# Side products of a token mix moved to other places among the steps of a triangular inverse

## The chip, the cores and the metric

The kernel runs on one core of a Trainium2 chip. The metric is the device time of one execution in microseconds (us), the median of the runs shown. Five engines work side by side, each through its own queue in order: TensorE (PE, its weight loads PEld), VectorE (DVE), ScalarE (ACT), GpSimd (POOL) and SyncE (SP), which issues most transfers. They wait for each other by semaphores: a `wait_ge` at the head of an engine's queue holds everything behind it.

## The reference, cut to what matters

One layer of a decoder trunk on 1024 tokens of 1024 channels. A normed input is projected; three token mixers run in parallel (an RWKV-7 time mix, a chunkwise mLSTM, a sliding-window attention); each mixer's output is projected and multiplied by a sigmoid gate per channel; the sum is projected out, and a mixture of 32 experts follows.

```
g_a, g_b, g_c = split(sigmoid(gate_logits), 3)
merged = g_a * (y_a @ w_br_a) + g_b * (y_b @ w_br_b) + g_c * (y_c @ w_br_c)
```

and inside the time mix, per token and head, with S a 64x64 state:

```
sa = S @ av_t
S = S * w_t + outer(sa, bv_t) + outer(v_t, k_t)
y_t = S @ r_t
```

The kernel does not step through tokens. It takes the recurrence in eight chunks of 128 tokens: within a chunk the dependence of the tokens on each other is a lower triangular 128x128 matrix per head, whose inverse is formed; the state is carried from chunk to chunk.

## The kernel before, in words

The program goes through projections, attention, mLSTM, the time mix, the merge of the three branches, the output projection with the router, and the experts. The change touches the time mix alone: the function `tmix` of TensorE's queue and the helper `side` that it calls.

**A chunk of the time mix.** `scores(c)` transposes the chunk's operands and multiplies them (L1250 and after; it waits for a_abkr, VectorE's operands). VectorE masks the four heads' products (L2306), GpSimd cuts them into levels (a_lo, L807), and VectorE starts the inverse a_T and its transpose a_Tt (L2317 to L2324). Then the inverse is built in steps q = 1 to 6. In each, TensorE multiplies a level by a_T (the burst called A1 here, which signals a_A1), ScalarE copies it out (L1822, L1823), TensorE multiplies it with a_Tt (the burst P2, which signals a_P2), and VectorE adds the result to a_T (L2330, L2331) and transposes it into a_Tt (L2334, L2336). A burst of the first steps is eight products of 64x64. After step 6 come Z, WU, the state products GS, and the outputs Y; then the scores of the next chunk. The previous chunk's output is turned by two transposes (`y_turned`, L1266) near a chunk's start; for chunk 0 it is the mLSTM's last output.

**The side products.** Between these steps TensorE works on the gates of two other mixers' branches, in 16 units, two a chunk. A unit holds 28 products of 128x128 by 256 columns, `gate_product(u, p, k)`, in seven groups p of four, and six branch products of 512 columns of the unit before, `branch(u - 1, k)`. A chunk has 80 slots, j = 0 to 79, unit 2c in the first 40 and 2c + 1 in the last 40. In a unit's 40 slots the first 28 are the gate products in order, and of the last 12 every other one is a branch product: slots 28, 30, 32, 34, 36, 38 of the first half, 68 to 78 of the second. The other six are empty, and unit 0 has no branch products. `side(c, j0, j1)` puts the slots of a stretch where it is called. On TensorE each product is two instructions.

**What sets the order.** It is written by hand, and each engine keeps its own. The side products use PSUM banks 6 and 7 in turn, so some of them wait until a bank was read:
- the first branch product (slot 28) waits for g_sum, count u + 2 of its unit u. VectorE gives it in `product_sums` (L2287, L2288), which for unit 2c stands behind the sum and the transposes of step q = 1, and for 2c + 1 in step 6.
- the first product of a unit (slot 0 and slot 40) waits for m_prod of the unit two before, from unit 2 on. VectorE gives it in `gated_half` (L2300), which for unit 2c - 1 stands in step q = 2 (first half) and q = 3 (second half), the first behind `middles` of the next chunk (L2175 to L2178, not in chunk 7). Slots 8 and 48 wait for the second half.
- later groups of a unit wait for g_out (copies by ScalarE) and s_made (sums of weights by GpSimd).

ScalarE's first copy of the second unit's last group, and the copy that Y waits for (a_sg), come behind WU in its queue. SyncE loads each unit's weights as its predecessor's groups finish. Behind the mix the merge follows, and the loads of the first experts' weights wait for it.

Of the kernel before, what the change touches and what calls it, by code (L numbers as in the profile page):

```python
# [21 lines left out]
def hybrid_block(nc, I, out, dram):  # L22
# [6 lines left out]
    with ctx:  # L29
# [13 lines left out]
        def sem(name):  # L43
            name = again.get(name, (name,))[0]
            if name not in sems:
                sems[name] = ctx.enter_context(nc.semaphore(name))
            return sems[name]
# [185 lines left out]
        def other(h, b):  # L233
            return halves[1 - halves.index(b)] if h >= 2 else b
# [658 lines left out]
        def _(pe):  # L893
# [342 lines left out]

            def side(c, j0, j1):

                for j in range(2 * j0, 2 * j1):
                    u, r = 2 * c + j // 40, j % 40  # L1240
                    if r < 28:
                        gate_product(u, r // 4, r % 4)
                    elif u and r % 2 == 0:
                        branch(u - 1, (r - 28) // 2)
# [18 lines left out]
            def y_turned(c):  # L1263
                pe.wait_ge(sem("mix_y"), NT + c + 1)
                for p in range(2):
                    ins = E.transpose(PS[0][:, ts(p, P)], a_y[:, 2 * p:2 * p + 2, :].rearrange("p a n -> p (a n)"), ident)  # L1266
                ins.then_inc(sem("mix_yT"), 1)

            def tmix(c, first=False):
                side(c, 0, 4)  # L1270
                if c:
                    pe.wait_ge(sem("a_tok"), c + 1)
                    y_turned(c - 1)
                else:
                    mlstm_turned(NT - 1)
                side(c, 4, 8)

                for q in range(1, 7):
                    side(c, 4 + 4 * q, 6 + 4 * q)
                    if q < 6:  # L1280
                        pe.wait_ge(sem("a_lo"), 12 * c + 2 * q + 2)
                    pe.wait_ge(sem("a_T"), 6 * c + q)
                    for h in (0, 2, 1, 3):
                        if q == 6:
                            ins = mm(PS[2][halves[1], ts(h, N)], a_sm[halves[0], h, 0, halves[1]], a_T[halves[0], h, :])
                            continue
                        for b in halves:
                            ins = mm(PS[5 if h >= 2 else 2][other(h, b), ts(h, N)], a_lo[q][b, h, :], a_T[b, h, :])
                    ins.then_inc(sem("a_A1"), 1)
                    side(c, 6 + 4 * q, 8 + 4 * q)  # L1290
                    pe.wait_ge(sem("a_A1s"), 6 * c + q)
                    pe.wait_ge(sem("a_Tt"), 7 * c + q)
                    if q == 6:
                        for h in range(H):
                            ins = mm(PS[4][halves[0], ts(h, N)], a_A1[halves[1], h, :], a_full[halves[1], h, halves[1]])
                        ins.then_inc(sem("a_Pt"), 1)
                        continue
                    for h in (0, 2, 1, 3):
                        for b in halves[0:1 if q == 5 else 2]:
                            o = other(h, b)  # L1300
                            ins = mm(PS[0 if h >= 2 else 3][b, ts(h, N)], a_Tt[o, h, :], a_A1[o, h, :])
                    ins.then_inc(sem("a_P2"), 1)
                    if q == 5:
                        for h in (0, 2, 1, 3):
                            for b in halves[::-1]:
                                o = other(h, b)
                                ins = mm(PS[5 if h >= 2 else 4][b, ts(h, N)], a_A1[o, h, :], a_Tt[o, h, :])
                        ins.then_inc(sem("a_Pt"), 1)

                pe.wait_ge(sem("a_tok"), c + 1)  # L1310
                for h in range(H):
                    ins = mm(PS[5][:, ts(h, N)], a_sm[:, h, 2, :], a_tok[:, 2, ts(h, N)])
                ins.then_inc(sem("a_Z"), 1)

                pe.wait_ge(sem("a_rk"), c + 1)
                pe.wait_ge(sem("a_sg"), 2 * c + 1)
                pe.wait_ge(sem("mix_done"), 2 * NT + c)
                for p in range(2):
                    mm(PS[0][:, ds(256 + 2 * p, 2)], a_rk[:, p, :], hd2)
                mm(PS[1][:, 256:512], a_sg, g2s).then_inc(sem("a_gb"), 1)  # L1320
                pe.wait_ge(sem("a_Zs"), c + 1)
                pe.wait_ge(sem("a_Tt"), 7 * c + 7)
                for h in range(H):
                    ins = mm(PS[2][:, ts(h, P)], a_full[:, h, :], a_AZ[:, h, :])
                ins.then_inc(sem("a_WU"), 1)
                side(c, 32, 34)
                pe.wait_ge(sem("a_WUs"), c + 1)
                for h in range(H):
                    a, p = h % 2, h // 2
                    rows = slice(64 * a, 64 * a + 64)  # L1330
                    mm(PS[3][rows, ts(p, P)], a_WU[:, h, 0:N], a_sm[:, h, 1, :])
                    ins = mm(PS[4][rows, ts(p, N)], a_WU[:, h, 0:N], a_tok[:, 0, ts(h, N)])
                for h in range(H):
                    a, p = h % 2, h // 2
                    rows = slice(64 * a, 64 * a + 64)
                    mm(PS[5][rows, ds(256 + 64 * p, N)], a_tok[:, 1, ts(h, N)], a_tok[:, 2, ts(h, N)], True, False)
                    ins = mm(PS[5][rows, ds(256 + 64 * p, N)], a_tok[:, 0, ts(h, N)], a_WU[:, h, N:P], False, True)
                ins.then_inc(sem("a_GS"), 1)
                side(c, 34, 36)
                pe.wait_ge(sem("a_Qs"), c + 1)  # L1340
                pe.wait_ge(sem("a_sg"), 2 * c + 2)
                if not first:
                    pe.wait_ge(sem("a_state"), c)

                for h in range(H):
                    o = PS[1][:, ts(h, N)]
                    mm(o, a_sm[:, h, 3, :], a_tok[:, 2, ts(h, N)], True, False)
                    mm(o, a_sm[:, h, 1, :], a_WU[:, h, N:P], False, True)
                for p in range(2):
                    for a, rows in enumerate(halves):  # L1350
                        mm(PS[3 + a][:, ts(p, N)], a_wr[rows, p, :], a_st[rows, p, :])
                for p in range(2):
                    for a, rows in enumerate(halves):
                        ins = mm(PS[3 + a][rows, ts(2 + p, N)], a_qs[rows, p, :], a_st[rows, p, :])
                ins.then_inc(sem("a_Y"), 1)
                side(c, 36, 40)
                if c < NT - 1:
                    scores(c + 1)
            pe.wait_ge(sem("a_prep"), 1)
# [1324 lines left out]
```

## Time and profile before

| | us |
|---|---|
| median of 3 runs | 1787.52 |
| lowest, highest | 1787.31, 1788.84 |
| the profiled execution's own time | 1786.76 |
| its span | 1785.0 |
| TensorE busy | 1651.8 |
| VectorE busy | 1072.8 |
| ScalarE busy | 464.0 |
| GpSimd busy | 371.3 |

The span is what the hardware profiler saw of one execution, from its first to its last instruction; the execution's own time is a little longer. The rows further below are of that execution. In a row of the timeline stand the start, the length, the engine, the line, the operation, the tile written and those read, the shapes and the number of instructions merged into it, and in brackets the idle time before it with the engine and line that ended it. Nearly all matmuls are recorded at L326, which is the helper `mm`; they are told apart by their shapes and times. The ends of matmuls are modelled. PEclk is the clock granted to TensorE as a share of full speed.

### The profile page before, as it was taken

To read this page: it belongs to the slowest core of one execution; us is meant where nothing else is said; L and a number is where in the kernel's file an instruction comes from. 1 tells how busy PE (TensorE), PEld (TensorE's weight loads), DVE (VectorE), ACT (ScalarE), POOL (GpSimd) and SP (SyncE) were. 2 spreads that over 40 slices of the span, in tenths; PEclk is the share of its full clock that TensorE was granted. 3 is DMA by queue.
4 is the path that set the end of the run, shared out by engine and by line. 5 is a ranking of instruction groups with operands and counts; after the bars stand their busy time and mean duration, and the time that the engine had idled before them with its cause. 6 is when DMAs were issued, how large, how long until landed. Compare 5 with 4: busy or idle time off the path is not lost.

```text
span 1785.0 us, 36515 instructions
## 1 busy us (share of the span) xinstructions
PE 1651.8 (93%) x15177; PEld 1007.9 (56%) x15177; DVE 1072.8 (60%) x2485; ACT 464.0 (26%) x1104; POOL 371.3 (21%) x471
## 2 busy tenths in 40 slices
PE   5999999999999899999999999987999999999990
PEld 3455444454444667767667645554777676555550
DVE  2486516555766365654665435555777877776754
ACT  5120323333444233322223221112222122112110
POOL 3030000000223564455554351010000000000003
PEclk9999999999999999999999999998999999999995
DMA  9377229000312512142122186488899999999997
GB/s 349 119 255 260 71 73 307 24 24 24 106 59 95 163 43 57 44 147 57 46 59 59 59 318 238 152 283 362 331 423 427 427 427 426 429 427 426 427 419 296
DMA packets 137660, 389.99 MB, mean 218 GB/s; under 512 B 13882, under 2 KB 83432, under 8 KB 124300
## 3 DMA queue, kind: packets, MB, share of 16 engines
q1 hardware_dynamic: 113744, 304.72, 45.0%
q10 hardware_dynamic: 15708, 54.73, 8.3%
q0 software_dynamic: 8112, 29.23, 4.5%
q8 instruction: 63, 1.03, 0.2%
q14 instruction: 33, 0.27, 0.0%
HBM read 335.29 MB, written 66.08 MB: 225 GB/s over the span
## 4 chain that ended last, share of the span: by engine, by line
PE 64%; DMA 16%; DVE 12%; SPq 3%; issue 2%; POOL 2%; ACT 1%; ACTq 0%; POOLq 0%; DVEq 0%
PE bank L326 63%; DMA arena<-in_w_e_out 11%; SPq L450 2%; DMA arena<-in_w_in 2%; DMA x_slots<-arena,ints 1%; DVE arena L2182 1%; DVE arena L2306 1%; POOL arena L887 1%; DMA arena<-y_slots,ints 1%; DVE arena L2319 1%; PE bank L1073 1%; DVE arena L2364 1%; POOL arena L807 1%; SPq L408 1%; DVE arena L2300 1%
## 5 line engine op out<-in xcount | busy, mean ns | idle before, releaser
L326 PE MATMUL bank<-arena 128*32 128x256 f32 (+11 forms) x14798 | 1608.5, 381 | 56.5 <-DVE arena L2324 6.3
L326 PEld LDWEIGHTS bank<-arena 128*32 128x32 f32 (+4 forms) x14798 | 963.1, 133 | 674.8 <-issue 442.1
L2576 DVE STREAM_TRANSPOSE arena<-arena 32x256 f32<-32x256 f32 x372 | 161.9, 435 | 5.6
L2586 DVE STREAM_TRANSPOSE arena<-arena 32x128 f32<-32x128 f32 x384 | 157.7, 411 | 4.8
L887 POOL DMA_INDIRECT arena<-y_slots,ints x16 | 17.2, 1078 | 544.0 <-DMA y_slots<-arena 538.9
L1899 ACT ACTIVATE arena<-bank 128x128 f32<-128x128 f32 x96 | 19.7, 278 | 396.3 <-PE bank L326 396.3
L2567 DVE TENSOR_TENSOR arena<-bank,arena 128x512 f32<-128x512 f32 x64 | 35.4, 557 | 101.4 <-PE bank L326 101.4
L1891 ACT ACTIVATE arena<-arena 128x96 f32<-128x96 f32 x248 | 92.1, 461 | 5.2 <-DVE arena L2576 5.2
L807 POOL TENSOR_TENSOR arena<-arena 64x256 f32<-64x256 f32 x96 | 70.2, 731 | 92.3 <-DVE arena L2306 85.5
L2330 DVE TENSOR_TENSOR arena<-arena,bank 128x128 f32<-128x128 f32 (+1 forms) x40 | 11.4, 285 | 95.9 <-PE bank L326 95.9
L2061 DVE RECIPROCAL arena<-arena 128x512 f32<-128x512 f32 x10 | 33.5, 3348 | 31.9 <-ACT arena L1609 31.9
L1789 ACT ACTIVATE arena<-bank 128x512 f32<-128x512 f32 (+1 forms) x48 | 25.2, 525 | 75.9 <-PE bank L326 75.8
L2028 DVE SCALAR_TENSOR_TENSOR arena<-arena 128x512 f32<-128x512 f32 x56 | 42.1, 752 | 2.0
L853 POOL DMA_INDIRECT x_slots<-arena,ints x16 | 15.7, 979 | 119.3 <-DVE ints L2456 116.8
L2558 DVE TENSOR_TENSOR arena<-arena,bank 128x128 f32<-128x128 f32 x96 | 21.8, 282 | 28.1 <-ACT arena L1899 26.7
L1822 ACT ACTIVATE arena<-bank 128x128 f32<-128x128 f32 x40 | 11.1, 278 | 101.3 <-PE bank L326 101.0
L2139 DVE SCALAR_TENSOR_TENSOR arena<-arena,bank 128x256 f32<-128x256 f32 x64 | 21.9, 414 | 25.1 <-PE bank L326 25.1
L1858 ACT ACTIVATE arena<-arena 128x1024 f32<-128x1024 f32 x8 | 8.5, 1057 | 107.0 <-DVE arena L2475 107.0
L688 POOL DMA_DIRECT2D y_slots<-arena x21 | 16.4, 1605 | 93.1 <-PE bank L326 58.9
L1688 ACT ACTIVATE arena<-bank 128x512 f32<-128x512 f32 x16 | 9.6, 598 | 93.5 <-PE bank L326 93.5
L697 POOL COPY arena<-arena 128x256 f32<-128x256 f32 x8 | 3.2, 399 | 144.5 <-DVE arena L2123 102.3
L743 POOL TENSOR_TENSOR arena<-arena 128x512 f32<-128x512 f32 x8 | 11.1, 1389 | 103.7 <-ACT arena L1744 103.7
(352 smaller groups left out, 1302.7 us busy)
## 6 DMA issues: line engine op xcount, KB each, us to landing
arena<-in_w_e_in SPq DMA_DIRECT2D x64, 2048.0 KB, 22.9
arena<-in_w_e_out SPq DMA_DIRECT2D x32, 2048.0 KB, 23.7
arena<-in_w_ada SPq DMA_DIRECT2D x12, 2048.0 KB, 12.5
arena<-in_w_in SPq DMA_DIRECT2D x48, 512.0 KB, 4.5
arena<-x_slots ACTq DMA_DIRECT2D x32, 512.0 KB, 10.3
y_slots<-arena ACTq DMA_DIRECT2D x32, 288.0 KB, 9.3
y_slots<-arena POOLq DMA_DIRECT2D x21, 384.0 KB, 18.2
arena<-in_w_in SPq DMA_DIRECT2D x3, 2048.0 KB, 24.3
```

The lines of the kernel that those rows point to most:

```text
L326: return nc.tensor.matmul(o, l, r, start=start, stop=stop)
L450: sp.dma_start(tb_d[h:h + 1, :, ts(slot, 1024)].rearrange("o p (k n) -> p (o k) n", k=4), HT[:, k:k + 4, ds(512 * h + 256 * q, 256)]).then ...
L807: G.tensor_tensor(a_lo[q][b], a_sm[b, :, 0, b], lvl[b, q, b].unsqueeze(1).to_broadcast([N, H, N]), ALU.mult).then_inc(sem("a_lo"), 1)
L887: pool.indirect_dma_start(out=f_y[t % 4][k], out_offset=None, in_=yslot_d, in_offset=bass.IndirectOffsetOnAxis(ap=ix[:, t:t + 1], axis=0))\
L1789: A.activation(dst, src, ACT.Copy).then_inc(sem("g_out"), 1)
L1891: ins = A.activation(e_xT[s][:, k, :], e_xT[s][:, k, :], ACT.Identity, scale=sc2e[:, k:k + 1], bias=sh2e[:, k:k + 1])
L2028: ins = STT(acc, w[:, k, :], cond[:, k:k + 1], acc, ALU.mult, ALU.add)
L2061: link(V.reciprocal(c_rs[half], c_rs[half]))
L2139: ins = STT(c_sc[:, 2 * i + a, :], dist[:, 1 if c else 0, :], -slope, PS[2 + 2 * a + i // 2][:, ts(i % 2, 2 * P)], ALU.mult, ALU.add)
L2567: TT(e_y[s][:, cols], PS[5 + u][:, 0:(512, 256)[u]], gt2[:, cols], ALU.mult).then_inc(sem("y_out"), 1)
L2576: ins = V.transpose(e_xT[s][ts(b, QT), :, ts(t, QT)], rows[:, :, b, :])
L2586: ins = V.transpose(hT[ts(q, QT), :, ts(t, QT)], e_h[ts(c, QT), r, :].rearrange("p (n k) -> p k n", k=4))
```

## The change

`side` now counts in single slots instead of pairs, and `tmix` takes the stretches from two tables. Numbered in single slots, what stands ahead of each step is (the slots already issued when the step comes):

| step | before | after |
|---|---|---|
| y_turned (chunks 1 to 7) | 8 | 12 |
| A1, P2 of q = 1 | 20, 24 | 25, 28 |
| A1, P2 of q = 2 | 28, 32 | 32, 36 |
| A1, P2 of q = 3 | 36, 40 | 40, 43 |
| A1, P2 of q = 4 | 44, 48 | 46, 49 |
| A1, P2 of q = 5 | 52, 56 | 52, 55 |
| A1 of q = 6, the last step's product | 60, 64 | 58, 61 |
| behind WU, behind GS, behind Y | 68, 72, 80 | 65, 70, 80 |

In chunk 0 the turning stands behind slot 8 in both. The products themselves, their waits, and the other engines' queues are the same; lines behind the change move up by one.

```
             def side(c, j0, j1):
-                for j in range(2 * j0, 2 * j1):
+                for j in range(j0, j1):
...
             def tmix(c, first=False):
-                side(c, 0, 4)
+                before, between = (12 if c else 8, 28, 36, 43, 49, 55, 61), (25, 32, 40, 46, 52, 58)
+                side(c, 0, before[0])
...
-                side(c, 4, 8)
-
                 for q in range(1, 7):
-                    side(c, 4 + 4 * q, 6 + 4 * q)
+                    side(c, before[q - 1], between[q - 1])
...
-                    side(c, 6 + 4 * q, 8 + 4 * q)
+                    side(c, between[q - 1], before[q])
...
-                side(c, 32, 34)
+                side(c, 61, 65)
...
-                side(c, 34, 36)
+                side(c, 65, 70)
...
-                side(c, 36, 40)
+                side(c, 70, 80)
```

In the rows of order that follow, arena is on-chip memory, bank a PSUM bank, and x8 eight products in a row. Some semaphores are named by what they served before: c_nm is g_sum, row the branch weights' arrival, b_conv is s_made, b_silu is g_out, fill_w and c_rs are the arrival of a unit's weights and token blocks, vecs_T of the last token blocks, and fill_wb that of the branch weights of the second kind.

TensorE in chunk 1, from the P2 burst of step 1 on, before:

```order
L326 MATMUL bank<-arena 64x64 [waits a_Tt,a_A1s]
L326 MATMUL bank<-arena 64x64 x7
L326 MATMUL bank<-arena 128x256 [waits b_conv,b_silu,vecs_T]
L326 MATMUL bank<-arena 128x256 x3
L326 MATMUL bank<-arena 64x64 [waits a_T,a_lo]
L326 MATMUL bank<-arena 64x64 x7
L326 MATMUL bank<-arena 128x512 [waits c_nm,row]
L326 MATMUL bank<-arena 128x512
```

The same place on TensorE after:

```order
L326 MATMUL bank<-arena 64x64 [waits a_Tt,a_A1s]
L326 MATMUL bank<-arena 64x64 x7
L326 MATMUL bank<-arena 128x512 [waits c_nm,row]
L326 MATMUL bank<-arena 128x512
L326 MATMUL bank<-arena 64x64 [waits a_T,a_lo]
L326 MATMUL bank<-arena 64x64 x7
```

The four products ahead of the A1 burst of step 2 are gone from here (they stand ahead of the P2 burst and of the first A1 burst), and the branch products that wait for g_sum moved from behind that A1 burst to ahead of it.

TensorE in chunk 1, from the A1 burst of step 3 on, before:

```order
L326 MATMUL bank<-arena 64x64 [waits a_T,a_lo]
L326 MATMUL bank<-arena 64x64 x7
L326 MATMUL bank<-arena 128x512 [waits b_silu,fill_wb]
L326 MATMUL bank<-arena 128x512
L326 MATMUL bank<-arena 64x64 [waits a_Tt,a_A1s]
L326 MATMUL bank<-arena 64x64 x7
L326 MATMUL bank<-arena 128x256 [waits m_prod,fill_w,c_rs]
L326 MATMUL bank<-arena 128x256 x3
```

The same step on TensorE after:

```order
L326 MATMUL bank<-arena 128x512 [waits b_silu,fill_wb]
L326 MATMUL bank<-arena 128x512
L326 MATMUL bank<-arena 64x64 [waits a_T,a_lo]
L326 MATMUL bank<-arena 64x64 x7
L326 MATMUL bank<-arena 128x256 [waits m_prod,fill_w,c_rs]
L326 MATMUL bank<-arena 128x256 x2
L326 MATMUL bank<-arena 64x64 [waits a_Tt,a_A1s]
L326 MATMUL bank<-arena 64x64 x7
```

The last two branch products moved ahead of the A1 burst, and the second unit's first product, which waits for m_prod, from behind the P2 burst to ahead of it.

TensorE around the turning of the last chunk's output, from the last transpose of the scores to the first A1 burst, before (the first row's sixteen are eight products of the scores and eight slots):

```order
L1253 MATMUL bank<-arena 128x128
L326 MATMUL bank<-arena 128x256 x16
L1266 MATMUL bank<-arena 128x128 x2
L326 MATMUL bank<-arena 128x256 x12
L326 MATMUL bank<-arena 64x64 x8
```

The same on TensorE after:

```order
L1253 MATMUL bank<-arena 128x128
L326 MATMUL bank<-arena 128x256 x20
L1266 MATMUL bank<-arena 128x128 x2
L326 MATMUL bank<-arena 128x256 x13
L326 MATMUL bank<-arena 64x64 x8
```

Four more slots stand ahead of the turning and one more behind it.

## Rows read from the trace of the kernel before

**Rows 1.** The page's head: span, and TensorE's busy time, share and instructions.
```profile
span 1785.0 us, 36515 instructions
PE 1651.8 (93%) x15177; PEld 1007.9 (56%) x15177; DVE 1072.8 (60%) x2485; ACT 464.0 (26%) x1104; POOL 371.3 (21%) x471
```
**Rows 2.** Stretch of one chunk: length; PE, PEld, DVE, ACT, POOL busy; PEclk; DMA.
```profile
697.64:752.44 54.80, 52.88 (x434) 38.32 (x433) 31.97 (x82) 15.96 (x37) 28.80 (x33) 1.00 0.21 54
```
**Rows 3.** TensorE's waits in that chunk: who waited for whom; total, times, longest.
```profile
PE bank L326 <- DVE arena L2324: 0.9, 1, 0.9
PE bank L1250 <- DVE arena L2191: 0.7, 1, 0.7
PE bank L326 <- DVE arena L2288: 0.3, 1, 0.3
```
**Rows 4.** Chain of waits through that chunk: start, length, what.
```profile
697.72 2.40 DVE arena L2306 x4
...
704.69 2.82 PE bank L326 x40
...
709.50 0.43 DVE arena L2288
...
752.52 2.40 DVE arena L2306 x4
```
**Rows 5.** Timeline of VectorE in that chunk.
```profile
709.50 0.42 DVE L2288 TENSOR_TENSOR arena<-arena,bank 128x256 f32<-128x256 f32 x1
...
712.48 0.29 DVE L2330 TENSOR_TENSOR arena<-arena,bank 128x128 f32<-128x128 f32 x1 [2.56 <-PE bank L326]
...
713.98 0.43 DVE L2175 TENSOR_SCALAR arena<-arena 128x2 f32<-128x2 f32 x1
...
716.23 0.68 DVE L2300 TENSOR_TENSOR arena<-arena,bank 128x512 f32<-128x512 f32 x1
...
718.59 0.69 DVE L2300 TENSOR_TENSOR arena<-arena,bank 128x512 f32<-128x512 f32 x1
```
**Rows 6.** Timeline of TensorE in that chunk, pieces between its bursts.
```profile
707.40 1.99 PE L326 MATMUL bank<-arena 128*128 128x256 f32 x8
709.33 0.46 PE L326 MATMUL bank<-arena 64*64 64x64 f32 x16
710.06 1.96 PE L326 MATMUL bank<-arena 128*128 128x512 f32 x4 [0.28 <-DVE arena L2288]
...
714.25 0.46 PE L326 MATMUL bank<-arena 64*64 64x64 f32 x16
714.64 1.98 PE L326 MATMUL bank<-arena 128*128 128x512 f32 x4
...
717.06 1.97 PE L326 MATMUL bank<-arena 128*128 128x256 f32 x8
...
749.47 3.72 PE L326 MATMUL bank<-arena 128*128 128x256 f32 x16
```
**Rows 7.** Stretches of TensorE's idle time and what followed, columns as in rows 2.
```profile
271.82:274.25 2.43, 0.00 (x0) 0.00 (x0) 1.57 (x3) 2.43 (x11) 0.00 (x0) 1.00 0.99 357
274.53:277.93 3.40, 3.19 (x16) 2.79 (x15) 1.57 (x3) 1.53 (x3) 0.00 (x0) 0.50 0.97 337
...
582.38:585.13 2.75, 0.00 (x0) 0.00 (x0) 1.75 (x3) 0.00 (x0) 1.41 (x2) 1.00 1.08 433
585.15:591.95 6.80, 5.85 (x14) 4.69 (x15) 1.41 (x3) 0.00 (x0) 6.33 (x7) 0.50 0.99 389
...
1019.74:1021.44 1.70, 0.00 (x0) 0.00 (x1) 1.63 (x3) 0.00 (x0) 0.84 (x1) 1.00 0.75 205
1021.44:1025.00 3.56, 3.56 (x9) 1.65 (x10) 3.05 (x9) 1.53 (x3) 0.57 (x2) 1.00 0.98 344
1732.98:1735.42 2.44, 0.00 (x0) 0.00 (x0) 2.26 (x6) 0.00 (x0) 0.00 (x0) 1.00 1.03 411
1735.44:1738.84 3.40, 3.38 (x32) 1.79 (x36) 0.00 (x0) 0.00 (x0) 0.00 (x0) 0.50 1.02 406
```

## The prediction

> **What bounds the kernel now.** I read the page first, then the waits of TensorE inside one chunk of the mix, then the chain of waits through that chunk, then the instructions of VectorE and TensorE around each wait, and last the granted clock beside TensorE's longest idle stretches. The page gives the span, 1785.0 us, and TensorE busy for 93% of it [rows 1]. The change touches the mix alone, eight chunks alike but for the first and last. A chunk takes 54.80 us: VectorE's first row of a chunk stands at 697.72 and again at 752.52 [rows 4]. In those 54.80 us TensorE is busy for 52.88 [rows 2], and three waits make up nearly all of the rest: 0.90 us ahead of the first A1 burst (for the turned a_T), 0.71 ahead of the scores' transposes (for VectorE's operands), 0.28 for VectorE's L2288 [rows 3]. In the chain of waits VectorE leads up to 704.69, then TensorE through the inverse, with one return to VectorE, L2288 at 709.50 [rows 4]; behind the state products VectorE leads again into the next chunk. There TensorE has side products to do meanwhile and idles only for those 0.71 and 0.90, so it is nearly the bound in that part and fully the bound in the inverse. It does the same work after the change; a chunk then lasts as long as before, less what its waits lose, plus what new waits cost. The whole question is which waits there are.
>
> **What goes.** Between the scores and the first A1 burst now stand 25 slots of side products instead of 20. Eight slots take 3.72 us (x16, two instructions a product) [rows 6], 0.46 a slot with the tail, so five take over 2 us and the wait of 0.90 us is covered. TensorE is then over 1 us late there against VectorE, which also covers the 0.4 us by which Y comes later (three products of 0.46 and one of 512 columns, 0.98 or half of 1.96 [rows 6], stand ahead of it instead of two of 512). Ahead of the scores stand five 512-column products instead of four, 0.86 to 0.98 us more, against a wait of 0.71: that goes too, and the scores' lateness is hidden, since they are done by 749.47 [rows 6] and VectorE takes them up at 752.52 [rows 4]. The wait of 0.28 for L2288 is replaced by the one below. An idle time counts from the modelled end of a matmul, which hangs over: a burst at 714.25 lets the next product start at 714.64, 0.39 later, so after the burst at 709.33 the product could have started at 709.72, and it started at 710.06 [rows 6]; 0.34 were lost where the wait shows 0.28. With 0.07 for each, what goes is 0.90 + 0.71 + 0.28 + 0.21 = 2.10 us a chunk.
>
> **The first new wait.** Slot 28 is the first 512-column branch product of the unit before. It writes bank 6 and waits for g_sum, which VectorE gives in L2287 and L2288 after reading that bank. VectorE does this once per chunk behind the first P2 burst: sum, transposes, then the two lines. Before, four products and the second A1 burst lay between, and still 0.34 us were lost. Now slot 28 stands directly behind the P2 burst. What TensorE started there before started at 707.40; the release came at 710.06 [rows 6], right behind L2288 of 709.50 plus 0.42 [rows 5]. VectorE's order is unchanged and it waits for that P2 burst, so nothing brings the release nearer: the wait is 710.06 - 707.40 = 2.66 us. Behind it in TensorE's queue stands the second A1 burst, for which all of the inverse waits, so none of it is hidden.
>
> **The second new wait.** Slot 40 is the first product of the chunk's second unit. It waits for m_prod from L2300, by which VectorE frees bank 6. That line stands behind the second P2 burst, the sum, the transposes and the next chunk's middles. Before, slot 40 stood behind the third P2 burst and was released the moment it came: L2300 runs from 716.23 for 0.68, the product starts at 717.06 [rows 5, 6]. Now it stands ahead of that burst, behind the third A1 burst. Slots 36 and 38 and the A1 burst follow the second P2 as before (the A1 at 714.25), so slot 40 comes up at 714.64 and waits to 717.06: 2.42 us [rows 6]. The third P2 burst is queued behind it. Counted from the second P2, VectorE's path from 712.48 to the end of L2300 is the same [rows 5]. In the last chunk the middles are missing; they take from 713.98 to 716.23 [rows 5], 2.25 us, so 0.17 is left. In chunk 0 neither wait exists: unit 0 has no branch products, and unit 1 asks for no m_prod.
>
> Next in line would be slot 48, which waits for the second L2300, done at 718.59 + 0.69 = 719.28, 2.2 us after the restart of 717.06 [rows 5, 6]. From the third P2 to slot 48 stand five products and an A1 burst, about 5 x 0.46 + 0.39 = 2.7. It holds, and costs at most 0.3. A possible 0.1 at Y, whose gate copy on ScalarE now comes behind later products, I also leave out. Both together bound the sum from above by 0.4 a chunk.
>
> **The sum without the clock.** Chunks 1 to 6: 2.66 + 2.42 - 2.10 = +2.98 each, 17.9. Chunk 7: 2.66 + 0.17 - 2.10 = +0.7. Chunk 0: three slots fewer stand ahead of its state products (65 against 68), and three more behind those of chunk 7; -1.3 and +1.3. Together +18.6. Everything after hangs on the end of the mix: the experts' first weights are asked for behind the merge. So it all arrives at the end.
>
> **The clock.** In a steady chunk TensorE now has no idle stretch above 0.9 us, and the granted clock is 1.00 [rows 2, 3]. The new gaps, counted as the profile does, are 2.66 and 2.42 less 0.07, 2.59 and 2.35. After the idle stretch of 2.43 us from 271.82 the clock was at 0.50 (1.2 GHz instead of 2.4) for the 3.40 us shown, after 2.44 idle from 1732.98 again, after that from 582.38 for 6.80; after 1.70 us from 1019.74 it stayed at 1.00 [rows 7]. So 2.59 lies inside what lowered it and 2.35 between. A dip of 3.40 us at half speed leaves 1.7 us of work undone, and TensorE is the bound in that stretch, so it costs 1.7. Bounds: none in 13 waits (0), or all (13 x 1.7 = 22.1). I take one a chunk for the seven first waits, 11.9: they are the ones inside the seen range, and of the second kind I take none, to balance first waits that may escape because dense work stands close on both sides.
>
> The Trainium skill, "TensorE: Matmul & The Clock Gate", section "HAM oscillation — how this bites in real kernels", advises only against idle gaps longer than either of these. By that rule there is no dip and the sum stays at +18.6. The trace differs: 2.43 us was enough [rows 7], so I give that rule a rival's chance.
>
> The profiled execution took 1786.76 us, 1.76 more than its span. 1786.76 + 18.6 + 11.9 = 1817.3; the median shown lies 0.76 above that execution, so the forecast is **1818**, slower.
>
> **Rivals.**
> Stalls without dips (three at most): 1787.5 + 18.6 = 1806, up to 1811. For it: the new waits are shorter than 582.38's, with dense work around; against it: rows 7. 22%.
> Every wait dips: 1787.5 + 18.6 + 22.1 = 1828. For it: 2.35 is close to 2.43. 12%.
> One of the two waits does not bite, say m_prod because TensorE arrives late enough: chunks 1 to 6 then gain 2.66 - 2.10 = 0.56 each, with 0.7 in chunk 7, +4: 1792. Against it: both releases hang on the same P2 bursts as TensorE. 4%.
> Faster: neither bites, and the filled waits stay won, 2.10 in seven chunks: -14.7, 1773. One mechanism: VectorE gives g_sum and m_prod by the time slots 28 and 40 come up. It decides from the point where L2288 ends 2.66 us and L2300 2.42 us nearer to their P2 bursts; the order on VectorE does not allow it. 4%.
> The moved products change nothing that ends last: 1787.5. It would need VectorE to be the bound of the inverse, and it idles there. 2%.
>
> **How the numbers follow.** The forecast, stalls and about half of them with a dip (four to ten), has 56%, by itself 1813 to 1824. The range reaches down to the case without dips and up to that with all: 1804 to 1829; left out are about one in ten below and little above. A measurement of this kernel can tell 0.2%, about 3.6 us, from no change: faster 0.04, same 0.02, slower 0.94.
>
> **What would show it.** In a chunk of the changed kernel, TensorE's waits should list VectorE's L2287 (L2288 before, a line up) at 2.6 us and L2299 (L2300) at 2.3 once each, no wait for a_T or the operands, and a chunk of 57.8 us, or 59.5 with a dip. Stretches of granted clock 0.50 should follow the first of these waits; none at all means 1806. If the waits for the sums are absent or under 1 us, or the chunk is shorter than 54.80, the forecast is wrong in its core.

## The result and the profile after

The changed kernel takes 1810.16 us (median of 4 executions, 1805.32 to 1812.73) where the kernel before takes 1787.41 (1785.94 to 1788.84): 22.75 us slower. The ratio on record is 1.0122, 95% interval 1.0108 to 1.0137 (the two medians alone give 1.0127). The forecast was 1818, its range 1804 to 1829. The profiled execution of after took 1810.84 us, 24.1 more than that of before; the readings below are of these two.

The page of after, its head (answers to [rows 1]):

```profile
span 1809.1 us, 36515 instructions
...
PE 1662.2 (92%) x15177; PEld 1012.7 (56%) x15177; DVE 1066.2 (59%) x2485; ACT 464.4 (26%) x1104; POOL 371.5 (21%) x471
```

The same instructions, and TensorE is busy for 10.4 us more: that is not more work but the same work at a lower clock, 7.4 us of it in the eight chunks and most of the rest behind them. The other 13.7 us of the span are idle time.

The chunks in a row, after: each stretch from VectorE's first row of a chunk (L2305) to that of the next, with the columns of [rows 2]; the last one ends where TensorE's wait behind the mix begins.

```profile
580.84:639.75 58.91, 52.51 (x441) 40.24 (x438) 29.20 (x78) 16.37 (x37) 31.12 (x33) 0.97 0.39 128
639.75:698.24 58.49, 54.44 (x434) 38.69 (x433) 30.62 (x81) 16.02 (x37) 28.85 (x33) 0.97 0.19 50
698.24:756.71 58.47, 54.38 (x434) 38.80 (x433) 30.67 (x82) 16.02 (x37) 28.84 (x33) 0.97 0.19 51
756.71:815.13 58.42, 54.14 (x433) 38.77 (x433) 30.84 (x81) 16.01 (x37) 28.80 (x33) 0.97 0.38 113
815.13:874.04 58.91, 54.34 (x433) 39.26 (x433) 31.15 (x81) 15.95 (x37) 28.84 (x33) 0.97 0.19 50
874.04:931.37 57.33, 52.75 (x433) 38.27 (x433) 31.14 (x81) 16.02 (x37) 28.81 (x33) 1.00 0.19 51
931.37:990.28 58.91, 54.35 (x434) 39.22 (x433) 31.14 (x82) 15.96 (x37) 28.82 (x33) 0.97 0.19 50
990.28:1041.71 51.43, 48.73 (x396) 33.87 (x395) 20.73 (x58) 10.55 (x24) 23.41 (x28) 0.97 0.11 30
```

The same for before: chunk 0, chunks 1 to 6 together, chunk 7.

```profile
581.64:642.84 61.20, 54.09 (x442) 41.34 (x439) 30.56 (x79) 16.39 (x37) 31.07 (x33) 0.94 0.38 123
642.84:971.64 328.80, 317.24 (x2594) 229.88 (x2593) 191.78 (x481) 95.75 (x217) 172.69 (x198) 1.00 0.24 65
971.64:1019.74 48.10, 46.92 (x396) 33.36 (x394) 20.07 (x58) 10.50 (x24) 23.24 (x28) 1.00 0.12 32
```

Chunks 1 to 6 took 350.53 us instead of 328.80, +21.73. Chunk 0 is 2.29 shorter, chunk 7 3.33 longer, what stands ahead of the mix took 0.80 less and what stands behind it 2.13 more: 24.10 together. One chunk of after, that from 874.04, has a PEclk of 1.00. It took 57.33, 2.53 more than a chunk of before, and TensorE's busy time in it is that of before (52.75 against 52.88): this is the change without the clock. The other five of the six are 1.1 to 1.6 us longer than it, at a PEclk of 0.97.

TensorE's waits in the chunk from 874.04, after (answers to [rows 3]):

```profile
PE bank L326 <- DVE arena L2287: 2.6, 1, 2.6
PE bank L326 <- DVE arena L2299: 2.0, 1, 2.0
```

The old three are gone and two new ones stand there, both for VectorE. The timeline of VectorE in that chunk, after (answers to [rows 5]):

```profile
886.75 0.42 DVE L2287 TENSOR_TENSOR arena<-arena,bank 128x256 f32<-128x256 f32 x1
892.04 0.29 DVE L2329 TENSOR_TENSOR arena<-arena,bank 128x128 f32<-128x128 f32 x1 [4.87 <-PE bank L326]
...
893.54 0.53 DVE L2174 TENSOR_SCALAR arena<-arena 128x2 f32<-128x2 f32 x1
893.99 0.16 DVE L2175 TENSOR_SCALAR arena<-arena 128x2 f32<-128x2 f32 x1
894.06 1.23 DVE L2176 TENSOR_TENSOR arena<-arena 128x2 f32<-128x2 f32 x1
895.33 0.16 DVE L2177 TENSOR_TENSOR arena<-arena 128x2 f32<-128x2 f32 x1
895.43 0.69 DVE L2299 TENSOR_TENSOR arena<-arena,bank 128x512 f32<-128x512 f32 x1
```

TensorE in the same place, after (answers to [rows 6]):

```profile
887.32 6.96 PE L326 MATMUL bank<-arena 128*128 128x512 f32 x60 [2.59 <-DVE arena L2287]
896.27 3.81 PE L326 MATMUL bank<-arena 128*128 128x256 f32 x44 [1.99 <-DVE arena L2299]
```

TensorE starts 0.15 us behind the end of L2287, and again 0.15 behind that of L2299: both releases work as read, with the inverse queued behind.

Four of these idle stretches in after and what followed each (columns as in [rows 7]): the first wait with a low clock behind it and without, the second wait with and without.

```profile
650.49:653.08 2.59, 0.00 (x1) 0.03 (x1) 2.25 (x7) 0.03 (x1) 2.38 (x4) 1.00 0.00 0
653.33:656.74 3.41, 3.41 (x12) 0.91 (x15) 0.00 (x0) 0.00 (x0) 3.33 (x6) 0.50 0.00 0
884.73:887.32 2.59, 0.00 (x1) 0.03 (x1) 2.25 (x7) 0.02 (x1) 2.38 (x4) 1.00 0.01 3
887.32:890.70 3.38, 3.38 (x23) 1.60 (x24) 0.00 (x0) 0.45 (x2) 3.30 (x5) 1.00 0.02 5
951.62:953.59 1.97, 0.00 (x0) 0.03 (x1) 1.79 (x3) 0.45 (x2) 1.89 (x2) 1.00 0.28 82
953.70:957.12 3.42, 3.42 (x23) 2.27 (x24) 0.03 (x1) 0.00 (x0) 0.24 (x1) 0.50 0.02 5
894.27:896.26 1.99, 0.01 (x1) 0.02 (x1) 1.82 (x3) 0.45 (x2) 1.91 (x2) 1.00 0.25 72
896.27:899.68 3.41, 3.41 (x32) 2.47 (x34) 1.36 (x5) 0.00 (x0) 0.35 (x1) 1.00 0.00 0
```

In chunks 1 to 7 of that execution there are six such dips to 0.50 (1.2 GHz), each 3.41 us long: four at first waits (from 653, 711, 769 and 1005 us on) and two behind second waits (838 and 954). Those from 711 and 769 set in 0.2 and 0.6 us before the wait was over, the one from 1005 came 1.3 us after it. The waits they belong to are seven first waits of 2.59 us and six second waits (three of 1.97 to 1.99, in chunks whose first wait had no dip; three of 1.5 to 1.7, in chunks whose first wait had one).

### The profile page after: what moved, and what is told of

It is laid out like the page before. It is cut to its first block, busy times and chain, and to the rows that moved or that the text cites. A ratio compares the mean times of both kernels' runs of the same rounds, so it can differ in the third digit from the quotient of the medians.

```text
span 1809.1 us, 36515 instructions
## 1 busy us (share of the span) xinstructions
PE 1662.2 (92%) x15177; PEld 1012.7 (56%) x15177; DVE 1066.2 (59%) x2485; ACT 464.4 (26%) x1104; POOL 371.5 (21%) x471
## 3 DMA queue, kind: packets, MB, share of 16 engines
q8 instruction: 63, 1.03, 0.2%
## 4 chain that ended last, share of the span: by engine, by line
PE 74%; DMA 13%; DVE 6%; SPq 2%; issue 2%; POOL 1%; ACT 1%; ACTq 0%; POOLq 0%; DVEq 0%
PE bank L326 72%; DMA arena<-in_w_e_out 9%; SPq L450 2%; DMA x_slots<-arena,ints 1%; POOL arena L887 1%; DMA arena<-in_w_ada 1%; DMA arena<-y_slots,ints 1%; PE bank L1073 1%; DMA arena<-in_w_in 1%; DVE arena L2585 0%; DVE arena L2335 0%; DVE arena L2060 0%; PE bank L1389 0%; DMA arena<-token_blocks 0%; DMA arena<-in_kn_g_c 0%
## 5 line engine op out<-in xcount | busy, mean ns | idle before, releaser
L326 PE MATMUL bank<-arena 128*32 128x256 f32 (+10 forms) x14798 | 1619.8, 382 | 74.7 <-DVE arena L2287 18.1
L326 PEld LDWEIGHTS bank<-arena 128*32 128x32 f32 (+3 forms) x14798 | 966.9, 134 | 700.4 <-issue 481.1
L2329 DVE TENSOR_TENSOR arena<-arena,bank 128x128 f32<-128x128 f32 (+1 forms) x40 | 11.4, 286 | 125.6 <-PE bank L326 125.5
L781 POOL TENSOR_TENSOR arena<-arena 128x256 f32<-128x256 f32 x16 | 11.6, 724 | 110.0 <-DVE arena L2287 110.0
```

The costliest lines, as they stand in the source:

```text
L326: return nc.tensor.matmul(o, l, r, start=start, stop=stop)
```

## The experiments

Theory: the two new waits for VectorE are the whole loss, partly as idle time, partly as clock; the filled waits are a gain that shows once the two are gone. Rivals: the early or the late part of the table costs by itself (side products ahead of the steps of the inverse make the inverse late); the lower clock has another cause than the waits. The kernel before ran beside each group, at 1787.89 us for the first four, 1789.02 for the next four and 1787.15 for the last four; ratios are to these.

### The first release earlier

VectorE's sums for slot 28 stand ahead of its own wait for the first P2 burst:

```
+                    if q == 1:
+                        product_sums(2 * c)
                     (wait for the P2 burst of step q, sum, transposes)
-                    if q == 1:
-                        product_sums(2 * c)
```

> The changed kernel with one edit on VectorE: the sums that give g_sum for a chunk's first unit stand ahead of the wait for the first P2 burst instead of behind the transposes that follow it. Two-waits theory: the first wait (2.66 us a chunk) is gone with its share of the clock's dips, the second stays at about 2; a chunk is 52.7 + 2.1 = 54.8 to 55, the time 1786 to 1791 us. Late-inverse rival (the loss comes from the first A1 burst standing behind 25 slots, whatever TensorE waits for): no change, about 1810.

Measured: 1789.61 us (10 executions), ratio 1.0006 (0.9993 to 1.0019). TensorE's waits in the chunk from 696.56:

```profile
PE bank L326 <- DVE arena L2299: 2.1, 1, 2.1
```

The first wait is gone; the second stands at 2.04 to 2.09, and chunks without a dip took 54.81, as before: one wait of some 2.1 cancels what was gained. There is one dip in chunks 1 to 7. So the first wait and its clock cost 1.0122 - 1.0006, or some 21 us; it is by far the larger part.

### The second release earlier

`gated_half` ahead of `middles` in step 2, so that VectorE frees bank 6 before the next chunk's small operands:

```
-                    if q == 2 and c < NT - 1:
-                        middles(c + 1)
                     (gated_half for q = 2 and 3)
+                    if q == 2 and c < NT - 1:
+                        middles(c + 1)
```

> The changed kernel with one edit on VectorE: in step 2 the first gated half, which gives m_prod, stands ahead of the next chunk's middles instead of behind them. Two-waits theory: the second wait is 0.1 us or less, the first stays at 2.66 with its dips; a chunk is about 55.4 without a dip, the time 1791 to 1800 us. Late-inverse rival: about 1810.

Measured: 1799.71 us, ratio 1.0059 (1.0038 to 1.0080). Two chunks of it, with and without a dip, and in the columns of [rows 2]:

```profile
697.99:755.04 57.05, 54.36 (x433) 38.81 (x433) 30.46 (x82) 16.04 (x37) 28.87 (x33) 0.97 0.19 52
755.04:810.49 55.45, 52.76 (x433) 38.28 (x433) 31.64 (x82) 16.07 (x37) 28.88 (x33) 1.00 0.40 119
```

The second wait is gone, the seven first ones stand at 2.59, and four of them have a dip. TensorE's busy time is 1.60 longer in the chunk with a dip, and so is the chunk: that is the price of one where nothing behind it takes part of it back.

### Both releases earlier

> The changed kernel with both edits on VectorE. Two-waits theory: neither wait is left, and the waits of 0.90, 0.71 and 0.28 us of the kernel before are filled too; a chunk is 52.7 to 53, no dip of the clock in the mix, the time 1772 to 1776 us, faster than both kernels. Late-inverse rival: about 1810; if the two waits are replaced by others of VectorE's or ScalarE's, 1780 to 1790.

Measured, with both edits: 1776.26 us, ratio 0.9927 (0.9904 to 0.9949). A chunk of it:

```profile
697.80:750.63 52.83, 52.73 (x433) 38.26 (x433) 31.65 (x82) 16.07 (x37) 28.82 (x33) 1.00 0.21 56
```

TensorE idles for 0.1 us of it. The table, with both edits, is then 1.97 us a chunk faster than before, and the rival that side products ahead of the inverse make it late falls. No dip stands in chunks 1 to 7, but the expectation of none in the mix was missed in chunk 0, which has 6.8 us at half clock (further below).

The same two edits in the kernel before, with the old places:

> The kernel before with both edits on VectorE, as a control. Two-waits theory: only the wait of 0.28 us goes, 0.34 us a chunk, 1784 to 1786 us. If the edits on VectorE bring time by themselves, whatever the order of the side products: 1775 or less.

Measured: 1785.92 us (10 executions), ratio 0.9991 (0.9977 to 1.0005), chunks of 54.42: the edits by themselves take 0.38 a chunk, the wait for L2288, and leave the 0.9 and 0.7 of [rows 3].

### The two parts of the table alone

Only the late places (from the P2 burst of step 5 on), the early ones as before:

```
-                before, between = (12 if c else 8, 28, 36, 43, 49, 55, 61), (25, 32, 40, 46, 52, 58)
+                before, between = (8, 24, 32, 40, 48, 55, 61), (20, 28, 36, 44, 52, 58)
```

> The late part of the change alone: the places of before up to the P2 burst of step 5 (8; 20, 24; 28, 32; 36, 40; 44, 48; 52), then those of the change (55; 58, 61; 65, 70, 80). Two-waits theory: no new wait, the wait for the scores' operands (0.71) is filled by the extra branch product, and about half of the 0.90 ahead of the first A1 burst; the 0.28 for the sums stays; about 1.3 us a chunk less, 1777 to 1780 us. Late-inverse rival: within 2 us of before, since the inverse starts as it did.

Measured: 1782.86 us, ratio 0.9970 (0.9956 to 0.9984), chunks of 53.98. TensorE's waits in the chunk from 695.78 of it:

```profile
PE bank L326 <- DVE arena L2323: 0.8, 1, 0.8
PE bank L326 <- DVE arena L2287: 0.3, 1, 0.3
```

The 0.71 ahead of the scores is gone and nothing new has come: 0.82 a chunk is the gain of the late part. The time is above the 1777 to 1780 expected: half of the 0.90 ahead of the first A1 burst should have gone too, and 0.82 of it is still there.

Only the early places (up to the A1 burst of step 5), the late ones as before:

```
-                before, between = (12 if c else 8, 28, 36, 43, 49, 55, 61), (25, 32, 40, 46, 52, 58)
+                before, between = (12 if c else 8, 28, 36, 43, 49, 56, 64), (25, 32, 40, 46, 52, 60)
...
-                side(c, 61, 65)
+                side(c, before[6], 68)
...
-                side(c, 65, 70)
+                side(c, 68, 72)
...
-                side(c, 70, 80)
+                side(c, 72, 80)
```

> The early part of the change alone: the places of the change up to step 5 (12; 25, 28; 32, 36; 40, 43; 46, 49; 52), then those of before (56; 60, 64; 68, 72, 80). Two-waits theory: both new waits as in the change, and the scores' wait of 0.71 stays, which the change fills: 0.8 us a chunk more than the change, 1812 to 1820 us. If the change's late part were what costs time: below 1805.

Measured: 1818.46 us, ratio 1.0166 (1.0145 to 1.0187). TensorE's waits in the chunk from 880.63, one without a dip, 58.20 us long:

```profile
PE bank L326 <- DVE arena L2287: 2.6, 1, 2.6
PE bank L326 <- DVE arena L2299: 2.1, 1, 2.1
PE bank L1250 <- DVE arena L2190: 0.7, 1, 0.7
```

The early part makes both new waits, and the 0.7 is back. 58.20 is 0.87 more than after's 57.33. All of the loss comes with the early part.

The late part together with both edits on VectorE:

> The late part of the table alone (chunk 53.99 us, ratio 0.997) with both moves on VectorE. If the early part of the table has a gain of its own once its waits are gone (the kernel with both moves has chunks of 52.83; the moves alone in the kernel before gave 0.38 a chunk): 53.5 to 53.7 us a chunk, ratio 0.995 to 0.9965. Rival, the moves on VectorE and the late part make the whole gain and the early part has none: 52.8 to 53.0 us a chunk, ratio 0.992 to 0.993.

Measured: 1780.82 us, ratio 0.9965 (0.9954 to 0.9977), chunks of 53.56. Against 52.83 with the whole table, the early part has a gain of its own, 0.73 a chunk, once its waits are gone. The rival falls.

### Is it the waits that lower the clock?

Products of unused values, which start at once, in the two places where TensorE stood idle in after, in chunks 1 to 7:

```
+                    if q == 2 and c:
+                        for _ in range(5):
+                            mm(PS[2][:, 0:256], ident, g2s)
                     side(c, before[q - 1], between[q - 1])
...
+                    if q == 3 and c:
+                        for _ in range(4):
+                            mm(PS[3][:, 0:256], ident, g2s)
                     side(c, between[q - 1], before[q])
```

> The changed kernel with TensorE kept at work while it waits: five products of a constant with g2s ahead of slot 28 and four ahead of slot 40, in chunks 1 to 7, into PSUM regions that the next burst overwrites; no result changes. Both waits end when they ended. Clock theory: no stretch of granted clock 0.50 follows a wait in the mix, each dip that goes gives 1.7 us, the time 1799 to 1803 us. Rival, the dips lie beside other waits and cost nothing: 1808 to 1813, or more if the added products make the waits longer.

Measured: 1807.42 us (1803.69 to 1813.36), ratio 1.0112 (1.0091 to 1.0133), outside the 1799 to 1803 of the clock theory and 0.6 short of the rival's range. The medians do not decide between them, as the interval overlaps that of after (1.0108 to 1.0137). A chunk of its profiled execution, which was the fastest of the four (1803.69):

```profile
695.97:753.34 57.37, 57.02 (x451) 41.52 (x451) 31.19 (x81) 16.02 (x37) 28.86 (x33) 1.00 0.19 51
```

In the trace the theory holds: TensorE is busy throughout, no dip stands between 280 and 1044 us, and all of chunks 1 to 6 took 57.36 to 57.39, after's 57.33 with nothing added. The expectation was wrong in two points: it forgot that the four products stand in the last chunk too, where there is no second wait (from its first row of VectorE to the wait behind the mix, chunk 7 took 51.44 us, against 49.86 in the next kernel, which lacks them: 1.6), and it took the clock's part in the median too high. By medians it stands 18.4 us above before; less the 1.6 this leaves 16.8 for the waits as such, and so some 6 of after's 22.75 for the clock, a rough figure with intervals that overlap so. Where the three other executions of this kernel lost their 3 to 10 us is not shown, as only one has a trace. A cleaner form followed: the kernel with the second release earlier ("GatedHalf moved" in the expectation), which has first waits alone, with five such products (a gap of 0.2 is left) and with two:

> The kernel with GatedHalf moved (first wait of 2.59 us stays, second is gone: chunks of 55.44 us without a dip of the clock, 57.03 with one, a dip in 4 of 7 chunks), with five products of unused values (the identity by a tile of the sums' source, into a bank that is overwritten) ahead of slot 28 in chunks 1 to 7; they leave some 0.23 us of the gap. Clock theory: the dips come from TensorE's standing still; all chunks 55.4 to 55.5 us, no dip between 600 and 1000 us, 4 times 1.6 = 6 us below the kernel with GatedHalf moved, 1.0025 times the kernel before (1791 to 1794 where before is 1787.9). Rival, the dips come from something else in these stretches (the banks, GpSimd's work, the hour of the program): 3 to 5 dips as before, ratio 1.005 to 1.007 (1798 to 1801).

Measured: 1793.77 us, ratio 1.0040 (1.0027 to 1.0053); all chunks from 1 to 6 took 55.43 to 55.50, and there is no dip between 593 and 1200 us.

> The same with two products of unused values in place of five: the gap at the first wait is some 1.65 us long instead of 2.59, and the chunk ends at the same time as with none. If the clock falls with any wait of this place: 3 to 5 dips, ratio to the kernel before 1.005 to 1.007. If a shorter gap spares the clock: 0 to 1 dip, chunks 55.4 to 55.5 us, ratio 1.0025 to 1.0035. In between (2 dips, 1.004) a gap of this length falls like the gaps near 2.0 us of the changed kernel, where 2 of 6 had a dip.

Measured: 1793.63 us, ratio 1.0035 (1.0022 to 1.0049); again 55.45 to 55.49 and no dip from 594 to 1037 us. One of its seven gaps and what followed:

```profile
711.28:712.81 1.53, 0.00 (x0) 0.03 (x1) 1.30 (x4) 0.00 (x0) 1.40 (x3) 1.00 0.00 0
712.81:716.20 3.39, 3.39 (x23) 1.61 (x24) 0.00 (x0) 0.45 (x2) 3.31 (x5) 1.00 0.00 0
```

The place in the program and the work of the other engines are the same as without the products, and the dips are gone: in these profiles TensorE's idle time is their cause. Gaps of 2.59 us gave four dips in seven, gaps of 1.53 none in seven. In the profiles chunks 1 to 6 took 339.16 us with the four dips and 332.77 without, 6.4 less, 1.6 a dip. The ratios differ by 0.0019, 3.4 us, less than those 6, with intervals that overlap: how many dips the other executions had is not recorded.

### Why the second wait was shorter than forecast

The second wait measured 1.99, not 2.35, since the four lines of `middles` took 1.89 us instead of 2.25. In before, two of them and GpSimd's instructions beside them:

```profile
714.39 0.69 DVE L2177 TENSOR_TENSOR arena<-arena 128x2 f32<-128x2 f32 x1
715.12 1.19 DVE L2178 TENSOR_TENSOR arena<-arena 128x2 f32<-128x2 f32 x1
```

```profile
714.34 0.72 POOL L786 TENSOR_TENSOR arena<-arena 128x256 f32<-128x256 f32 x1
715.03 1.27 POOL L770 TENSOR_TENSOR arena<-arena 128x512 f32<-128x512 f32 x1
```

L2177 ends at 715.08 and L786 at 715.06; L2178 at 716.31 and L770 at 716.30. GpSimd in after, to be held against VectorE's rows above:

```profile
892.78 1.27 POOL L772 TENSOR_TENSOR arena<-arena 128x512 f32<-128x512 f32 x1
894.00 1.27 POOL L773 TENSOR_TENSOR arena<-arena 128x512 f32<-128x512 f32 x1
895.35 1.27 POOL L775 TENSOR_TENSOR arena<-arena 128x512 f32<-128x512 f32 x1
```

L2176 began 0.06 behind L773 and ended with it (895.29 and 895.27); L2177, which began just ahead of L775, took 0.16. So each of these small instructions of VectorE that came behind a running one of GpSimd lasted until that one ended. Not every instruction of VectorE is held so: the sum L2329 at 892.04, which reads a PSUM bank, took 0.29 beside a GpSimd instruction, as without one. The test holds GpSimd's sums back until VectorE is through:

```
+                if c:
+                    pool.wait_ge(sem("m_prod"), 2 * (2 * c - 1) + 1)
                 weight_sums(2 * c + 1)
```

> The changed kernel with one wait more on GpSimd: the weight sums for a chunk's second unit begin only when the first gated half is done, so that no GpSimd instruction runs beside VectorE's middles. Collision theory (two of the middles' four small operations stretch until a GpSimd instruction ends): the middles take about 0.5 us instead of 1.4 to 1.9, the second wait falls from 2 to about 0.6, the time 1798 to 1804 us. Rival (the middles are slow by themselves): no change, 1808 to 1812, or more if the later weight sums hold up TensorE.

Measured: 1805.45 us, ratio 1.0087 (1.0070 to 1.0104), 1.5 above what the theory expected, in a group in which before took 1.6 more than in the first comparison. VectorE in the chunk from 869.81 of it, the last of the four lines and the release (lines two further than in after):

```profile
889.65 0.16 DVE L2179 TENSOR_TENSOR arena<-arena 128x2 f32<-128x2 f32 x1
889.76 0.69 DVE L2301 TENSOR_TENSOR arena<-arena,bank 128x512 f32<-128x512 f32 x1
```

TensorE's waits in that chunk, which has no dip and took 55.90 us:

```profile
PE bank L326 <- DVE arena L2289: 2.6, 1, 2.6
PE bank L326 <- DVE arena L2301: 0.5, 1, 0.5
```

Without GpSimd beside them the four lines take 0.44 us and the second wait 0.5: of its 1.99 us 1.45 were this collision. The chunk is 1.43 shorter than after's 57.33. In the median less came back, since five of the seven first waits had a dip here and, with the second wait short, the four in chunks 1 to 6 cost 1.6 each.

### A version that beats both

Both edits on VectorE, and other places in chunk 0:

```
-                before, between = (12 if c else 8, 28, 36, 43, 49, 55, 61), (25, 32, 40, 46, 52, 58)
+                before = (12, 28, 36, 43, 49, 55, 61) if c else (8, 24, 28, 44, 49, 55, 61)
+                between = (25, 32, 40, 46, 52, 58) if c else (20, 26, 42, 46, 52, 58)
```

> The kernel with both moves on VectorE, with other numbers for chunk 0 alone (side products ahead of the slots 8, 24, 28, 44, 49, 55, 61 and 20, 26, 42, 46, 52, 58), so that its three short waits between bursts of products are filled otherwise. If these waits made the 6.8 us at half clock in chunk 0 (606.0 to 612.8 in the profile of the kernel with both moves; that chunk took 63.3 us): chunk 0 takes 59 to 61 us, the others 52.8 as there, and the ratio to before is 0.9905 to 0.992 (1771 to 1774 where before is 1787.9). If not: 63 us again and 0.992 to 0.994, as with both moves (0.9927).

Measured: 1773.87 us, ratio 0.9931 (0.9918 to 0.9944). Chunk 0 of it:

```profile
581.15:641.27 60.12, 54.50 (x441) 41.00 (x438) 30.27 (x79) 16.27 (x37) 31.08 (x33) 0.94 0.38 124
```

Chunk 0 of the kernel with both edits and the old numbers:

```profile
581.64:644.94 63.30, 56.93 (x441) 43.24 (x438) 29.82 (x78) 16.38 (x37) 31.09 (x33) 0.89 0.36 119
```

3.2 us less, without the 6.8 us at half clock, and the others took 52.8 to 52.9; but the ratio is that of the kernel with both edits alone, outside the 0.9905 to 0.992 expected. The profile of that kernel is of the slowest of its four executions (1779.65); the others may not have had that dip. Either version is 0.7% faster than the kernel before; that the new places in chunk 0 add to it was not shown.

## Why the prediction was right, and where it missed

**What goes.** Forecast 2.10 us a chunk. Measured, with the same 0.07 on each new gap: 54.80 + 2.66 + 2.06 - 57.33 = 2.19, of it 0.82 by the late part. At the two ends the step put one gain into the wrong chunk. No scores follow in the last chunk, so the 0.71 with its 0.07 could not go there, and +0.7 should have been +1.5. Scores do follow in chunk 0; one of its waits in before is

```profile
PE bank L1250 <- DVE arena L2191: 0.7, 1, 0.7
```

and after has none there, so that chunk gains the 0.78 which the forecast gave to the last. Without the clock's part, chunk 0 came to -0.9 (of its -2.29, 1.35 is a shorter low clock at its very start, 5.25 us for sixteen products instead of 6.60) and chunk 7 to +1.8 (3.33 less a dip of 1.6), against forecasts of -1.3 and +2.0. With the 0.78 in its right place the forecasts are -2.1 and +2.8, so the two offsets of 1.3 were each about 1 us too large; why is not shown. Both errors cancel between the two chunks, so the sum, +0.8, met the forecast of +0.7 though neither chunk did.

**The first new wait.** Forecast a gap of 2.59; it measured 2.59 in all seven chunks. Taking the release to be where it was, and the product to start where its predecessor had, was enough.

**The second new wait.** Forecast a gap of 2.35, found 1.97 to 1.99, and 1.5 to 1.7 behind a dip. The mechanism was right; the term was mis-sized, as it took the 2.25 us of the middles [rows 5] as fixed, while most of that is waiting for GpSimd and moves with its phase. Behind a dip TensorE also comes to slot 40 later, which takes 0.3 to 0.5 off the wait.

**Slot 48 and Y** show no wait in after; they cost nothing, as assumed.

**The sum without the clock.** Forecast +2.98 a chunk and +18.6; measured +2.53 a chunk, 15.2 for six and 0.8 for the ends, 16.0. The second wait makes 2.2 of the difference of 2.6; what goes, 0.09 a chunk more than forecast, makes the rest.

**The clock.** Forecast seven dips by 1.7, 11.9. In the profiled execution there were six, but four at first waits and two behind second ones, for which the prediction took none; that the count came so near is luck. Their size missed as well: where the second wait follows it takes part of the delay back, and the dips behind first waits in chunks 1 to 3 cost 1.1 each; the two behind second waits, in chunks 4 and 6, and that in chunk 7 cost 1.6 each. Together 1.16 + 1.14 + 1.09 + 3 x 1.58 = 8.1. This term is most of the miss: the 1817.3 forecast for such an execution, less 2.6 for the waits and 3.8 for the clock, is 1810.9, and it took 1810.84 (0.80 and 1.35 less ahead of the mix and at its start, and 2.13 more behind it, cancel). The median lies 0.68 below that execution where the forecast put it 0.76 above, which is the rest of the miss.

One of the rows behind this term was misread: TensorE's idle time from 582.38 was not 2.75 us but 3.72, up to 586.10, where token blocks had arrived; 2.75 is the part before the clock fell. So 2.59 still lay between gaps that had lowered the clock, but the one above it was much longer than the forecast took it to be.

The Trainium skill, "TensorE: Matmul & The Clock Gate", section "HAM oscillation — how this bites in real kernels", warns of gaps longer than either new wait, and by that rule none would dip. The rows differ: at first waits of 2.59 us there were dips in 4 of 7 (after), 4 of 7 (second release earlier), 4 of 7 (early part alone) and 5 of 7 (GpSimd held back).

**The rivals.** Stalls without dips (1806) is near what the kernel with both waits filled measures (1807.42, 1.6 of it by its added products). Neither came the case of a dip at every wait (1828), nor that of one wait that does not bite (1792). The latter, with m_prod in time, is the kernel with the second release earlier: it measured 1799.71, and 1793.77 and 1793.63 in the two forms whose profiles show no dip in chunks 1 to 7. The rival on the faster side named its condition, L2288 and L2300 nearer to their P2 bursts by 2.66 and 2.42, and a gain of 14.7; with VectorE's order changed so, the gain was 11.6 us by medians (1787.89 to 1776.26).

## What to carry to other kernels

Work that is moved to fill an idle stretch brings its own waits along: for every instruction that moves, look up what releases it and when, and whether anything else then stands behind it in the queue. Here the table was good and the releases too late; two helper calls moved on the releasing engine turned 1.2% slower into 0.7% faster. To price the clock's part of a wait, fill the wait with products that nobody uses: the chunk stays as long, and what goes is the clock.

## What the runs showed of the hardware that was not expected

Small instructions of VectorE with both inputs in on-chip memory (128x2) take 0.16 us alone and up to 1.23 us behind a GpSimd instruction of 1.27 us that started first, ending within 0.02 us of it. The Trainium skill, "SBUF — State Buffer", section "SBUF: two separate sides", says that the two engines share a pair of ports under an exclusive lock, held for the whole instruction by whichever starts first, also against VectorE's instructions with two inputs there while GpSimd reads there too. The rows agree, also in that L2177, which began 0.02 us ahead of L775, was not held.

The same gap of 2.59 us in the same place lowered the clock in 17 of 28 chunks of four kernels and not in the other 11; gaps of 1.97 to 2.10 did in 3 of 11 (2 of 3 in after, 1 of 6 with the first release earlier, 0 of 2 with the early part alone); gaps of 1.53 in 0 of 7. That a gap's length decides is thus shown only for these places in chunks 1 to 7, and only between 1.5 and 2.6 us; what decides between the chunks of one length is left open here. Elsewhere the clock fell near shorter gaps: behind the mix of after from 1052.69 us on, 2.35 us after a gap of 1.03, and in chunk 0 of the kernel with both edits from 606.01 on, among waits of 0.56 to 0.70.
